# A fused hybrid layer on one Trainium2 core: hidden rows of the last expert block turned earlier, the last loads reordered and split, and three of eight final tiles scaled by ScalarE and GpSimd

### What does this kernel compute?

```python
def hier_moe(h, w_group, b_group, w_expert, b_expert, w_gate, w_up, w_down):
    ...
    gates = jnp.einsum('tke,tk->te', jax.nn.one_hot(expert_id, MOE_EXPERTS, dtype=f32), ew).astype(t.dtype)
    y = jnp.zeros_like(t)
    for e in range(MOE_EXPERTS):
        he = jax.nn.silu(t @ w_gate[e]) * (t @ w_up[e])
        y = y + gates[:, e:e + 1] * (he @ w_down[e])
    return y.reshape(bsz, length, d)

def reference(...):
    ...
    h = h + mixed @ w_out[layer]
    h = h + hier_moe(rms_norm(h, norm_ffn_g[layer]), ...)
    h = rms_norm(h, final_norm_g)
    return h[:, N_META:]
```

### What was edited?

The hidden rows of the last block are turned by TensorE before the last down chunk of the block before it, instead of behind that block; their high and low parts go into a part of `XH` and `XL` that is free by then, and ScalarE and VectorE split them one place earlier in their order. The norm's weights are loaded once the last hidden rows exist, ahead of the residual rows, and the residual rows come in two transfers of four tiles, each waited for by itself. In the final loop VectorE computes the mean square of tile t - 1 ahead of the add of tile t. Tiles 1, 3 and 5 are scaled by the inverse root on ScalarE and multiplied by the norm's weights on GpSimd. Earlier, `FOLD` is built by three GpSimd additions instead of one VectorE reduction before attention.

```diff
@@ -1436,7 +1436,6 @@
         h1_d = nc.dram_tensor("h1_d", (X + P, D), F32, kind="Internal").ap()
         prd_ready, lam_sum, lame_ready, nlam_ready = (
             sem(n) for n in ("prd_ready", "lam_sum", "lame_ready", "nlam_ready"))
-        fold_ready = sem("fold_ready")
         qk_done, max_ready, exp_done, a_ready, ring_ready, ring_free = (
             sem(n) for n in ("qk_done", "max_ready", "exp_done", "a_ready", "ring_ready", "ring_free"))
         asq_ready, ams_ready, oa_ready = sem("asq_ready"), sem("ams_ready"), sem("oa_ready")
@@ -1504,6 +1503,9 @@
             link(nc.gpsimd.tensor_scalar(GS8, GS8, 1.0 - LAM_INIT, None, ALU.mult))
             pool.wait_ge(ffn_loaded, 48)
             nc.gpsimd.tensor_tensor(WRT, WRT, par[:, P_GMIX:P_GMIX + KD].unsqueeze(2).to_broadcast([P, KD, 32]), ALU.mult).then_inc(pool_filled, 1)
+            link(nc.gpsimd.tensor_tensor(FOLD, ident[:, 0:32], ident[:, 32:64], ALU.add))
+            link(nc.gpsimd.tensor_tensor(FOLD, FOLD, ident[:, 64:96], ALU.add))
+            nc.gpsimd.tensor_tensor(FOLD, FOLD, ident[:, 96:128], ALU.add).then_inc(pool_filled, 1)
             for p in range(NT + 1):
                 if p < NT:
                     pool.wait_ge(ams_ready, p + 1)
@@ -1541,7 +1543,6 @@
             dve_maximum(dve, 0, 0)
             dve_maximum(dve, 0, 1)
             dve_lambda(dve, link)
-            nc.vector.tensor_reduce(FOLD, ident.rearrange("p (j i) -> p i j", i=32), AX.X, ALU.add).then_inc(fold_ready, 1)
             dve.wait_ge(nlam_ready, 1)
             for n in range(NSTEP):
                 if 1 <= n <= NJOB:
@@ -1743,8 +1744,7 @@
                     mm = nc.tensor.matmul(b[32 * j:32 * j + 32, 0:P], WRT[:, k], XT2[:, n % 2, k], start=(k < 4), stop=(k >= 4))
             else:
                 pe.wait_ge(ring_free, part_at[n])
-                if n == 0:
-                    pe.wait_ge(fold_ready, 1)
+                pe.wait_ge(pool_filled, 6)
                 mm = nc.tensor.matmul(b[:, 0:20], RPART, FOLD[:, 0:20], start=True, stop=True)
             mm.then_inc(ring_ready, 1)
 
@@ -2058,6 +2058,10 @@
 
             return not last or par + ahead < 2
 
+        def hidden_split(last_block):
+
+            return (XH[:, 1, 0:FF // P], XL[:, 1, 0:FF // P]) if last_block else (HH, HLO)
+
         def sp_experts(sp):
             sp.wait_ge(out_done, NT)
             for half in range(2):
@@ -2200,13 +2204,17 @@
             turn_x(0, 1)
             pe_slot_weights(pe)
 
-            def body(j, par, first, last):
-                b = 2 * j + par
+            def turn_hidden(b, last_block):
                 pe.wait_ge(he_ready, b + 1)
-                pe.wait_ge(xl_ready, 2 * b + (4 if has(par, last, 1) else 2))
+                pe.wait_ge(xl_ready, 2 * b + (2 if last_block else 4))
                 for k in range(FF // P):
                     mm = nc.tensor.transpose(ps[:, 6, P * k:P * k + P], HE[:, P * k:P * k + P], ident)
                 mm.then_inc(het_ready, 1)
+
+            def body(j, par, first, last):
+                b = 2 * j + par
+                if not (par and last):
+                    turn_hidden(b, False)
                 if has(par, last, 1):
                     gate_up(b + 1, 1 - par, b)
                 pe.wait_ge(hl_ready, b + 1)
@@ -2216,7 +2224,9 @@
                     pe.wait_ge(ye_copied, 2 * b)
                 for place, (kind, k) in enumerate(chunks(not has(par, last, 1))):
                     if kind == "down":
-                        product(b, place, k, FF // P, HH[:, k], HLO[:, k], 0 if par and last else 4)
+                        if last and not par and k == FF // P - 1:
+                            turn_hidden(b + 1, True)
+                        product(b, place, k, FF // P, *(v[:, k] for v in hidden_split(par and last)), 0 if par and last else 4)
 
             return blocks(pe, body)
 
@@ -2261,9 +2271,9 @@
                         act.wait_ge(wdn_loaded, 16 * b + 32)
                         act.sem_inc(act_seen, 1)
                     higher(b, place, kind, k, q_next if kind == "gu" else q)
-                    if place == RING - 1:
+                    if place == (RING - 2 if par and last else RING - 1):
                         act.wait_ge(het_ready, b + 1)
-                        nc.scalar.copy(HH, ps[:, 6, :].rearrange("p (k q) -> p k q", k=4)).then_inc(hh_ready, 1)
+                        nc.scalar.copy(hidden_split(par and last)[0], ps[:, 6, :].rearrange("p (k q) -> p k q", k=4)).then_inc(hh_ready, 1)
                 if has(par, last, 1):
                     silu(b + 1, 1 - par)
                 if has(par, last, 2):
@@ -2297,6 +2307,11 @@
             def hidden(b, par):
                 dve.wait_ge(sg_ready, b + 1)
                 nc.vector.tensor_tensor(HE, SG, ps[:, 2 * par + 1, :], ALU.mult).then_inc(he_ready, 1)
+
+            def hidden_lower(b, last_block):
+                h, lo = hidden_split(last_block)
+                dve.wait_ge(hh_ready, b + 1)
+                nc.vector.tensor_tensor(lo, ps[:, 6, :].rearrange("p (k q) -> p k q", k=4), h.bitcast(F32), ALU.subtract).then_inc(hl_ready, 1)
 
             def outputs_of(b, par, b_is_first):
                 dve.wait_ge(chunk_used, down_used(b, False))
@@ -2339,15 +2354,17 @@
                 b = 2 * j + par
                 q, q_next = buffers(dve, b, par, last)
                 for place, (kind, k) in enumerate(chunks(not has(par, last, 1))):
+                    if place == RING - 2 and par and last:
+                        hidden_lower(b, True)
                     if place % RING < RING - 1:
                         lower(b, place, kind, k, q_next if kind == "gu" else q)
                     if place == RING - 1:
-                        if (par or not first) and not (par and last):
-                            outputs_of(b - 1, 1 - par, first)
-                        dve.wait_ge(hh_ready, b + 1)
-                        nc.vector.tensor_tensor(HLO, ps[:, 6, :].rearrange("p (k q) -> p k q", k=4), HH.bitcast(F32), ALU.subtract).then_inc(hl_ready, 1)
                         if par and last:
                             split_outputs_of(b - 1, 0)
+                        else:
+                            if par or not first:
+                                outputs_of(b - 1, 1 - par, first)
+                            hidden_lower(b, False)
                 if has(par, last, 1):
                     hidden(b + 1, 1 - par)
                 if has(par, last, 2):
@@ -2362,7 +2379,8 @@
                 output_lower(1, h)
 
 
-        y_added, ob_ready = sem("y_added"), sem("ob_ready")
+        y_added, ob_ready, ob_by_pool, ob_scaled = sem("y_added"), sem("ob_ready"), sem("ob_by_pool"), sem("ob_scaled")
+        BY_POOL = (1, 3, 5)
         out_stored = [sem(f"out_stored{i}") for i in range(NOUT)]
 
         def bank(t):
@@ -2370,12 +2388,16 @@
             return (2, 6, 4)[t % 3]
 
         def sp_final(sp, pairs):
-            sp.wait_ge(ye_stored, 32 * pairs - 32)
-            sp.dma_start(H1, h1_d[0:X].rearrange("(t p) d -> p t d", p=P)).then_inc(late_loaded, 16)
             sp.wait_ge(he_ready, 2 * pairs)
             sp.dma_start(GFN, a["final_norm_g"].to_broadcast([P, D])).then_inc(late_loaded, 16)
+            sp.wait_ge(ye_stored, 32 * pairs - 32)
+            for i in range(2):
+                sp.dma_start(H1[:, 4 * i:4 * i + 4], h1_d[512 * i:512 * i + 512].rearrange("(t p) d -> p t d", p=P)).then_inc(xb_loaded[i], 16)
             for t in range(NT):
-                sp.wait_ge(ob_ready, t + 1)
+                if t in BY_POOL:
+                    sp.wait_ge(ob_by_pool, BY_POOL.index(t) + 1)
+                else:
+                    sp.wait_ge(ob_ready, t + 1 - sum(v < t for v in BY_POOL))
                 sp.dma_start(out[P * t:P * t + P, :], OUTB[:, t % NOUT]).then_inc(out_stored[t % NOUT], 16)
             for i in range(NOUT):
                 sp.wait_ge(out_stored[i], 16 * len(range(i, NT, NOUT)))
@@ -2405,18 +2427,37 @@
                 nc.scalar.activation(SQF, H1[:, t], ACT.Square, accum_out=SS2[:, t:t + 1]).then_inc(ss2_ready, 1)
                 act.wait_ge(va2_ready, t + 1)
                 nc.scalar.activation(SD2[:, t:t + 1], VA2[:, t:t + 1], ACT.Sqrt).then_inc(sd2_ready, 1)
+                if t - 1 in BY_POOL:
+                    s = t - 1
+                    act.wait_ge(rs2_ready, NT + 1 + BY_POOL.index(s))
+                    if s >= NOUT:
+                        act.wait_ge(out_stored[s % NOUT], 16 * (s // NOUT))
+                    nc.scalar.activation(OUTB[:, s % NOUT], H1[:, s], ACT.Identity, scale=RS2[:, s:s + 1]).then_inc(ob_scaled, 1)
+
+        def pool_final(pool):
+            pool.wait_ge(late_loaded, 48)
+            for i, s in enumerate(BY_POOL):
+                pool.wait_ge(ob_scaled, i + 1)
+                nc.gpsimd.tensor_tensor(OUTB[:, s % NOUT], OUTB[:, s % NOUT], GFN, ALU.mult).then_inc(ob_by_pool, 1)
 
         def dve_final(dve, link):
```

(14 more changed lines are left out.)

### What did one profiled run look like?

One profiled execution on the slowest core, in us unless ns is written; L12 is line 12 of the kernel. 1 busy time (PEld: TensorE's weight loads), 2 busy tenths in 40 slices (PEclk: granted clock), 3 DMA queues, 4 the chain that ended last, 5 costly groups with the idle time before them and its releaser, 6 DMA issues. The chain is left out here.

```text
span 1235.7 us, 21740 instructions
## 1 busy us (share of the span) xinstructions
PE 1105.4 (89%) x7046; PEld 877.7 (71%) x7046; DVE 830.9 (67%) x1212; ACT 627.1 (51%) x987; POOL 453.2 (37%) x291
## 2 busy tenths in 40 slices
PE   4999899999978969999999937999999999999995
PEld 4898899999967546555555415877877787877873
DVE  4797746553467356444444177898878889898987
ACT  5521111166432345444433224787767787877863
POOL 1220211122000101101112113687857886977970
PEclk9999999999988879999999968999999999999998
DMA  7206223132044350011111484679799897786444
GB/s 255 100 26 88 68 63 91 58 99 69 20 87 106 139 192 1 18 35 51 39 65 69 137 306 159 201 277 361 236 377 365 295 312 256 256 269 188 121 143 177
DMA packets 85156, 190.78 MB, mean 154 GB/s; under 512 B 7744, under 2 KB 27712, under 8 KB 84432
## 3 DMA queue, kind: packets, MB, share of 16 engines
q1 hardware_dynamic: 78464, 165.74, 39.2%
q0 software_dynamic: 6624, 24.12, 8.3%
HBM read 220.66 MB, written 31.51 MB: 204 GB/s over the span
## 5 line engine op out<-in xcount | busy, mean ns | idle before, releaser
L2183 PE MATMUL ps<-split 128*128 128x512 f32 x1728 | 417.4, 398 | 18.4 <-DVE split L2281 10.8
L2183 PEld LDWEIGHTS ps<-split 128*128 128x128 f32 x1728 | 321.9, 190 | 95.8 <-DVE split L2281 16.9
L2229 ACT CAST split<-weights 128x1024 fp32r (+1 forms) x288 | 298.2, 1052 | 105.0 <-PE ps L2183 88.9
L2281 DVE TENSOR_TENSOR split<-weights,split 128x1024 fp32r<-128x1024 f32 x216 | 303.2, 1457 | 47.4 <-ACT split L2229 46.8
L452 PE MATMUL ps<-xsplit,wsplit 128*128 128x384 f32 (+2 forms) x1440 | 249.7, 328 | 0.0
L2126 POOL TENSOR_TENSOR split<-weights,split 128x1024 fp32r<-128x1024 f32 x72 | 204.7, 2843 | 99.9 <-ACT split L2229 99.1
L452 PEld LDWEIGHTS ps<-xsplit,wsplit 128*128 128x128 f32 x1440 | 227.3, 189 | 5.6 <-issue 0.8
L238 POOL TENSOR_TENSOR wsplit<-mem,wsplit 128x1024 fp32r<-128x1024 f32 x22 | 55.5, 2521 | 260.1 <-ACT wsplit L307 260.1
L1761 PE MATMUL ps<-mem 128*128 128x512 f32 x256 | 116.9, 600 | 5.0 <-DVE mem L1591 4.8
L1563 DVE TENSOR_REDUCE sml<-ps 128x1 f32<-128x1040 f32 (+7 forms) x64 | 46.5, 769 | 81.5 <-PE ps L1705 81.5
L1647 ACT COPY mem<-ps 128x512 f32<-128x512 f32 (+3 forms) x48 | 21.5, 481 | 137.4 <-PE ps L1722 88.7
(11 more groups left out here) (417 smaller groups left out, 1408.7 us busy)
## 6 DMA issues: line engine op xcount, KB each, us to landing
weights<-in_w_down SPq DMA_DIRECT2D x26, 2048.0 KB, 17.0
weights<-in_w_gate SPq DMA_DIRECT2D x50, 1024.0 KB
weights<-in_w_up SPq DMA_DIRECT2D x50, 1024.0 KB
mem<-in_w_in SPq DMA_DIRECT2D x22, 512.0 KB, 4.2
mem<-in_x SPq DMA_DIRECT2D x10, 512.0 KB, 4.2
mem<-in_w_out SPq DMA_DIRECT2D x1, 4096.0 KB, 13.0
h_d<-mem SPq DMA_DIRECT2D x8, 512.0 KB, 2.6
xn_d<-mem SPq DMA_DIRECT2D x8, 512.0 KB, 2.6
```

The source lines that it names most:

```text
L2183: mm = nc.tensor.matmul(ps[:, bank + h, :], x, w[place % RING][:, 512 * h:512 * h + 512], start=(k == 0 and p_ == 0), stop=(k == n - 1 and ...
L2229: nc.scalar.copy(WH[place % RING], raw(kind, k, q)).then_inc(wh_ready, 1)
L2281: nc.vector.tensor_tensor(WL[place % RING], raw(kind, k, q), WH[place % RING].bitcast(F32), ALU.subtract).then_inc(wl_dve, 1)
```

### What were the times without the change?

| what | before |
|---|---|
| median of 3 runs | 1237.52 us (1233.7 to 1241.04) |
| the profiled execution, its time and its span | 1237.72 us, 1235.7 us |
| busy share of the span, PE, DVE, ACT, POOL | 89%, 67%, 51%, 37% |
| granted TensorE clock, 1184.7 to 1194.3 us | 1.00 |
| granted TensorE clock, 1197.5 to 1204.9 us | 0.77 |
| VectorE busy of the 23.9 us from 1208.8 to 1232.7 us | 21.31 us |
| ScalarE square of one final tile (128x1024) | 1045 ns |

### What happened to the run time?

The edit hardly moved the run time (+0.45%).

The changed kernel is slower: 1241.08 us median of 20 runs (1232.92 to 1245.11) against 1234.25 us of the kernel before in 20 runs, ratio 1.0045, 95% interval 1.0027 to 1.0062, or 3.3 to 7.7 us. The profiled execution took 1240.59 us, span 1238.8 us.

The account below looks back on a forecast made before the run. The end was taken as bound by TensorE's stop, residual rows and norm weights landing at 1208.76, then eight VectorE tiles 2.95 us apart. Terms -2.3 - 2.1 + 1.3, about -3, gave 1234.5 us, range 1230 to 1239.5.

Parts of the forecast that it names:

- the first add: VectorE's first add of a final tile, ahead of the tile loop: put at 1206.5 instead of 1208.78, 2.3 us saved.
- the saving in the loop: Final tile loop: three scalings leave VectorE, 3.8 us, but it waits longer for ScalarE's squares; about 2.1 us remain saved.
- the collisions: Final tile loop: one or two of GpSimd's three products collide with VectorE's scalings, 1.3 us given back.
- the forecast's other way: Kernel's end: all three products collide, 1.84 us each; held-up stores and a slowed scatter cost some 2 us; 3 us slower, 1240.5.
- The reasoning about the transfers: Before the first add: first 2 MB of residual rows there near 1202, so the first tile's sums decide, not the transfers.
- the stop of 2.86 us ahead of the last down product: TensorE before the last down product: the earlier turn removes the stop, ending TensorE about 2.5 us sooner, perhaps 4.

### Why was the prediction wrong?

The main cause of the measured outcome is the sharing of three final tiles between ScalarE and GpSimd. With the new final loop alone, put into the kernel before, the time rose by a ratio of 1.0049 (1.0024 to 1.0075), as much as the whole change did (1.0045); the changed kernel with all tiles back on VectorE came to 1.0010 (0.9987 to 1.0034), and with GpSimd's products cut to 8 columns to 1.0000.

The forecast was a gain of about 3 us; the median of the changed kernel is 6.8 us higher, 3.3 to 7.7 us by the ratio's interval. Term by term, timed from the start of the last turn of gathered rows in one trace each of the kernel before, the changed kernel and the changed kernel with GpSimd's products cut to 8 columns: the first add +0.65 us instead of -2.3, the saving in the loop -1.64 instead of -2.1, the collisions +3.71 instead of +1.3, the end behind the loop +1.57 instead of nothing; the sum is +4.29. No term turned the sign by itself: without the earlier first add the forecast gain is all but gone (-3.1 + 2.95 us), and the collisions and the end make it a loss.

- **The collisions on VectorE, forecast at 1.3 us, were mis-sized.** The forecast had one or two collisions and a price of 1.84 us for each, which makes 1.8 to 3.7 us; its 1.3 lies below its own price for one. Two scalings of tiles that VectorE keeps met a GpSimd product and took 2.33 and 2.75 us instead of 1.28: 2.5 us. A third cost, a wait of 1.25 us for the store of tile 1, stood only in the forecast's other way, not in its sum: tile 4 uses the same buffer, and a tile that goes through ScalarE and GpSimd is stored late, here by another 0.99 us because its product was itself held up by a scaling. Together they are 3.77 us; with the products cut to 8 columns the eight tiles took 3.71 us less. The Trainium skill, "SBUF — State Buffer", section "SBUF: two separate sides", says that VectorE with two SBUF inputs and a GpSimd operation that reads SBUF share a port pair that the one which starts first holds for its whole instruction. The traces agree: a scaling that began inside a product ended 1.09 us after it, both times, and a product that began 0.19 us after a scaling took 3.33 us, where one that began alone took 2.34, while VectorE's add, which reads PSUM, took 1.21 us beside it.

- **The saving in the loop, forecast at 2.1 us, was not far off in size and wrong in its source.** With the products cut to 8 columns the eight tiles took 22.20 us instead of 23.84, 1.64 less. But with no tile shared at all they took 22.45: 1.39 us come from VectorE's new order, which hides the root, and only 0.25 us from moving three scalings of 1.28 us away. That the size came near is luck: the forecast gave the saving to the moved scalings and nothing to the order. In a tile that VectorE doesn't scale it waits about 1.15 us for ScalarE's square before it can go on.

- **The end behind the loop was left out of the sum.** The stores of tiles 5, 6 and 7 leave within 1.1 us, because tile 5's waits for GpSimd and the queue keeps its order; the last lands in 4.1 us instead of 2.6, and the span ends 4.65 us after the last scaling instead of 3.08: 1.57 us. With the products of 8 columns this stayed (4.49); with no tile shared it went (3.13).

- **The earlier first add, forecast 2.3 us sooner, did not come.** The reasoning about the transfers held: they no longer decide, and the last scatter was not slowed (6.7 us to landing, 6.8 before). But the stop of 2.86 us ahead of the last down product, which the forecast took away, only shrank to 1.86: the low part of the hidden rows stood behind weight splits, one of which took 2.83 us instead of 1.21 beside a GpSimd subtraction. From the same mark the down product started only 1.12 us sooner and ended 1.21 us sooner, not 2.5. And the order of VectorE's work decided more than the forecast allowed for: its next weight split met GpSimd's subtraction too (3.33 us instead of 1.21), the one-hot rows, last in that order, came 2.1 us later, and TensorE waited for them. So the first add was 0.65 us later. With that weight split put ahead of the hidden rows' low part it came 1.07 us sooner again; that shows the order as the cause of this part, in one trace.

- **The other way that the forecast named** (all three products collide, stores held up, a scatter slowed, 3 us slower) is in kind what happened, but for the scatter, and with two collisions at VectorE's cost instead of three. Its 1240.5 us lay outside the stated range, so it weighed too little in the forecast.

What stays open: the traced end accounts for 4.3 us (3.6 with the loop alone), inside the measured intervals of 3.3 to 7.7 and 3.0 to 9.2 us but below their middles. Whether moving `FOLD` to GpSimd or anything else ahead of the end adds to it was not tried alone. With all tiles back on VectorE, and these parts still in, the ratio was 1.0010 and at most 1.0034, which leaves little room for it.

### What carries over to other kernels?

Work taken off a busy engine is worth only what that engine can do meanwhile: look for the next thing that it must wait for, here a square on ScalarE, before counting the moved time as saved. Where GpSimd and VectorE both read two SBUF operands, list the start times of their instructions side by side; here each overlap cost the one that began later about what was left of the other, and one GpSimd product made a VectorE scaling 1.47 us longer, more than the 1.28 us of the scaling that it replaced. A tile that takes a longer way also holds its output buffer and, in an ordered store queue, the finished tiles behind it.

### What was not expected of the hardware?

TensorE's lowered clock did not always fall on the same work. After a pause of 1.86 us ahead of the last down product, the changed kernel ran that product at a granted clock of 0.77 (7.31 us, hidden behind VectorE's work). With all tiles back on VectorE, and the same work up to there, it ran at 1.00 after 1.85 us (5.73 us), and the sums that the first add waits for then had 0.74: the first add came 5.63 us after the sums' start (1206.39 to 1212.02) instead of 4.03 (1204.21 to 1208.24). The kernel before and the same kernel with the new final loop differ likewise: after pauses of 2.86 and 2.83 us the product took 7.40 us at 0.77 in the one and 5.75 us at 1.00 in the other, whose sums up to the first add also ran at 1.00. One execution of each shows this.

Cutting GpSimd's product from 1024 to 8 columns still left 1.15 to 1.23 us of it.
